# Sample values of a cross-attention in four column groups, and the third norm's squares folded on VectorE

**Profile.** The page is one execution under the profiler, slowest core; times in us unless marked ns, Lnnn a source line. Parts: engine busy times, 40 slices in busy tenths (PEclk is TensorE's granted clock), DMA queues, the critical chain, the costliest instruction groups (busy, mean ns, idle before and its releaser), DMA issues.

```text
span 433.8 us, 8528 instructions; the slowest of 8 cores (429.8 to 433.8 us)
## 1 busy us (share of the span) xinstructions
PE 420.3 (97%) x3539; PEld 392.7 (91%) x3539; DVE 220.5 (51%) x579; ACT 133.4 (31%) x280; POOL 40.0 (9%) x61
## 2 busy tenths in 40 slices
PE   8999999999998899999999999999999999999994
PEld 8899999999994587889999978899999999999993
DVE  1994965654857787446341354323533333333334
ACT  3437120028715576652123443200200000000012
POOL 0103000049010000390000000000000000000000
PEclk9999999999998999999999999979999999999998
DMA  7996946879973000008979755628688888888821
GB/s 197 313 315 73 273 103 158 262 220 277 262 242 108 2 2 2 4 2 284 316 230 280 221 178 190 222 71 274 199 295 290 293 288 293 283 286 280 296 85 51
DMA packets 26686, 86.95 MB, mean 200 GB/s; under 512 B 5005, under 2 KB 6873, under 8 KB 25736
## 3 DMA queue, kind: packets, MB, share of 16 engines
q1 hardware_dynamic: 23048, 74.81, 54.3%
q0 software_dynamic: 2480, 10.49, 8.9%
q10 hardware_dynamic: 1120, 1.11, 0.9%
HBM read 82.23 MB, written 3.64 MB: 198 GB/s over the span
## 4 chain that ended last, share of the span: by engine, by line
PE 91%; DVE 5%; issue 2%; ACT 1%; POOL 0%; DVEq 0%; POOLq 0%
PE ps L1045 19%; PE ps L538 12%; PE ps L567 10%; PE ps L1053 9%; PE ps L660 6%; PE ps L1005 5%; PE ps L949 5%; PE ps L804 3%; PE ps L544 2%; PE ps L813 2%; PE ps L714 2%; PE ps L700 2%; PE ps L622 2%; PE ps L1026 2%; PE ps L774 1%
## 5 line engine op out<-in xcount | busy, mean ns | idle before, releaser
L1045 PE MATMUL ps<-from_compression,weight_ring 128*128 128x134 f32 x704 | 84.3, 277 | 0.4 <-issue 0.4
L1045 PEld LDWEIGHTS ps<-from_compression,weight_ring 128*128 128x128 f32 x704 | 82.3, 189 | 0.6 <-issue 0.6
L1074 DVE TENSOR_TENSOR weights_low<-weight_ring,weights_high 128x1024 fp32r<-128x1024 f32 (+2 forms) x23 | 27.3, 1185 | 49.1 <-ACT weights_high L1569 46.9
L1053 PE MATMUL ps<-biases,weight_ring 128*128 128x134 f32 x352 | 43.6, 277 | 0.0
L1569 ACT ACTIVATE weights_high<-weight_ring 128x1024 fp32r<-128x1024 f32 (+2 forms) x25 | 25.6, 1028 | 56.1 <-PE ps L660 25.7
L1053 PEld LDWEIGHTS ps<-biases,weight_ring 128*128 128x128 f32 x352 | 41.7, 190 | 0.0
L1795 ACT ACTIVATE values<-values,small 128x134 f32<-128x134 f32 x22 | 9.0, 407 | 103.0 <-DVE values L1525 103.0
L1517 DVE TENSOR_TENSOR values<-ps,root 128x134 f32<-128x134 f32 x22 | 6.5, 298 | 53.3 <-PE ps L1045 53.2
L538 PE MATMUL ps<-from_compression,weight_ring 128*128 128x134 f32 x256 | 30.0, 278 | 0.0
L538 PEld LDWEIGHTS ps<-from_compression,weight_ring 128*128 128x128 f32 x256 | 29.7, 189 | 0.2 <-DVE from_compression L1442 0.2
L567 PE MATMUL ps<-tokens_high,weights_low 128*128 128x388 f32 (+2 forms) x80 | 22.4, 322 | 0.0
(11 more groups left out here) (355 smaller groups left out, 859.3 us busy)
## 6 DMA issues: line engine op xcount, KB each, us to landing
weight_ring<-in_w_up SPq DMA_DIRECT2D x22, 512.0 KB, 5.4
weight_ring<-in_w_gate SPq DMA_DIRECT2D x22, 512.0 KB, 5.3
weight_ring<-in_w_down SPq DMA_DIRECT2D x22, 512.0 KB, 5.5
weight_ring<-in_w_fm SPq DMA_DIRECT2D x12, 512.0 KB, 10.4
weight_ring<-in_w_mk SPq DMA_DIRECT2D x8, 512.0 KB, 9.9
weight_ring<-in_w_o SPq DMA_DIRECT2D x8, 512.0 KB, 7.0
weight_ring<-in_w_xq SPq DMA_DIRECT2D x8, 512.0 KB, 5.4
weight_ring<-in_w_mv SPq DMA_DIRECT2D x8, 512.0 KB, 5.2
```

The source lines that it names most:

```text
L1045: last = nc.tensor.matmul(bank[2 * s + j % 2][:, 0:NQ], w[:, k, :], HN[:, k, :], start=k == 0, stop=k == KD - 1)
L1053: last = nc.tensor.matmul(bank[4 + o // 2][:, NQ * (o % 2):NQ * (o % 2 + 1)], w[:, 0, P * o:P * (o + 1)], ACTS[(j - 1) % 3], start=j == 1 ...
L1074: tt(to, ring.at(i), high, ALU.subtract).then_inc(w_low_v, 1)
```

**Starting point.**

| what | value |
|---|---|
| measured time, median of 3 runs | 434.34 us (434.33 to 436.93) |
| the profiled execution's own time | 435.63 us |
| its span, slowest core (core 1) | 433.8 us |
| spans of cores 0 to 7 | 430.2, 433.8, 431.5, 429.8, 432.3, 432.6, 433.5, 432.2 us |
| TensorE busy, weight load busy | 97%, 91% of the span |
| VectorE, ScalarE busy | 51%, 31% |
| chain that ended last, TensorE's share | 91% |
| granted clock from 278 to 290 us, cores 0 to 7 | 0.86, 0.72, 0.86, 1.00, 0.73, 0.86, 0.72, 0.72 |
| folding of the second norm's squares on VectorE | 1.19 us for two adds and 0.30 us for one, 218.96 to 220.49 us |
| second norm's root on ScalarE to VectorE's reciprocal | reciprocal begins at 221.55 us |

**Reference program.**

```python
def _cross_attend(h, mk, mv, p):
    n, t = h.shape[:2]
    q = (h @ p['w_xq']).reshape(n, t, XA_HEADS, XA_HEAD_DIM)
    logits = jnp.einsum('nthd,nmhd->nhtm', q, mk).astype(jnp.float32) * XA_HEAD_DIM ** -0.5
    pr = jax.nn.softmax(logits, axis=-1).astype(mv.dtype)
    o = jnp.einsum('nhtm,nmhd->nthd', pr, mv).reshape(n, t, D_MODEL)
    return o @ p['w_xo']

def _conv_ffn(h, prev, p):
    t = h.shape[1]
    a = h @ p['w_up']
    g = h @ p['w_gate']
    ext = jnp.concatenate([prev, a], axis=1)
    c = p['conv_b']
    for i in range(CONV_W):
        c = c + ext[:, i:i + t] * p['conv_w'][i]
    return (jax.nn.gelu(c) * g) @ p['w_down'], ext[:, t:]
...
    x = x + _cross_attend(_rmsnorm(x, p['g_xa']), mem_k, mem_v, p)
    f, conv_new = _conv_ffn(_rmsnorm(x, p['g_ffn']), conv_prev, p)
    x = x + f
```

**Patch.** The sample's 16 small products with the values as weights become 8 products with the probabilities as weights (32 columns, one group of 32 columns for each head) and the values as a moving tile of 256 columns, into one PSUM bank. VectorE copies that result out, two transposes on TensorE turn it back to features on partitions, and VectorE copies the 4 sample columns of all 8 pieces into place. TensorE waits for the prompt's values in two halves instead of all at once. For the third norm VectorE adds the eight pieces of squares to one (the function `fold`, which the first two norms use already), and one product with the ones takes the place of eight; it now stands behind the first gate product instead of behind the first up product.

```diff
@@ -287,6 +287,7 @@
         PX = vv[:, 1072:1072 + 1536].rearrange("p (x m) -> p x m", x=6)
         PXO = raw[:, 0:8 * (HALO + OWN)].rearrange("p (x t n) -> p x t n", x=XH, t=2)
         PXS = raw[:, 8 * (HALO + OWN):8 * (HALO + OWN) + 2 * P].rearrange("p (t n) -> p t n", t=2)
+        XSO = fm_all[:, 2 * R:2 * R + 2 * P]
         EXT = [vv[:, 2700 + 136 * b:2836 + 136 * b] for b in range(2)]
         CT = [vv[:, 3000 + NQ * b:3000 + NQ * (b + 1)] for b in range(2)]
         GL = [vv[:, 3280 + NQ * b:3280 + NQ * (b + 1)] for b in range(2)]
@@ -331,6 +332,7 @@
         w_low_v, ws_came, xq_came, ident_came, u_scaled, rs_made, q_out, q_scaled = (S(n) for n in ("weights_low_made_v", "ws_came", "xq_came", "ident_came", "u_scaled", "rs_made", "queries_out", "queries_scaled"))
         v_out_a, v_out_d, v_turned, mem_folded = (S(n) for n in ("v_out_by_act", "v_out_by_dve", "v_turned", "mem_folded"))
         n_folded = S("norm_folded")
+        xs_done, xs_copied, xs_turned = S("sample_values_done"), S("sample_values_copied"), S("sample_values_turned")
         x_high_d, sq_half = S("x_high_by_dve"), S("squares_half")
         k_high, k_low, pe_made = S("keys_high"), S("keys_low"), S("pe_made")
         mem_high, mem_low = S("mem_high"), S("mem_low")
@@ -962,10 +964,8 @@
 
                 def sums(m):
 
-                    if m < 3:
-                        pe.wait_ge(n_sq, m + 1)
                     for k in range(KD):
-                        if m == 3 and k % 2 == 0:
+                        if k % 2 == 0:
                             pe.wait_ge(n_sq, m + 1 + k // 2)
                         last = nc.tensor.matmul(norm_bank(m)[:, 0:NQ], ones[:, :], SQ[:, k, :], start=k == 0, stop=k == KD - 1)
                     last.then_inc(n_sum, 1)
@@ -1014,20 +1014,26 @@
                             last.then_inc(x_turned, 1)
                 pe.wait_ge(x_copied, 3)
                 pe.wait_ge(smv_came, 16)
-                for mine in range(2):
-                    if mine:
-                        pe.wait_ge(mv_taken, 2)
-                        pe.wait_ge(mv_taken_a, 2)
-                    for c in range(KD):
-                        x, cols = c // 2, slice(P * c, P * (c + 1))
-                        to = bank[4 + c // 3][:, NQ * (c % 3):NQ * (c % 3 + 1)]
-                        for t in range(2):
-                            if mine:
-                                last = nc.tensor.matmul(to[:, Q_HALO:NQ], MV[:, t, cols], PXO[:, x, t, :], start=t == 0, stop=t == 1)
-                            else:
-                                nc.tensor.matmul(to[:, 0:TS], SMV[:, t, cols], PXS[:, t, 32 * x:32 * x + TS], start=t == 0, stop=t == 1)
-                        if mine and c in (2, 5, 7):
-                            last.then_inc(x_pv, 1)
+                for t in range(2):
+                    for x in range(XH):
+                        rows = slice(32 * x, 32 * x + 32)
+                        last = nc.tensor.matmul(bank[7][rows, 0:2 * P], PXS[:, t, rows], SMV[:, t, 2 * P * x:2 * P * (x + 1)], start=t == 0, stop=t == 1)
+                last.then_inc(xs_done, 1)
+                for c in range(KD):
+                    if c % 4 == 0:
+                        pe.wait_ge(mv_taken, 1 + c // 4)
+                        pe.wait_ge(mv_taken_a, 1 + c // 4)
+                    if c == 3:
+                        pe.wait_ge(xs_copied, 1)
+                        for i in range(2):
+                            last = nc.tensor.transpose(bank[7][:, P * (2 + i):P * (3 + i)], XSO[:, P * i:P * (i + 1)], ident[:, :])
+                        last.then_inc(xs_turned, 1)
+                    x, cols = c // 2, slice(P * c, P * (c + 1))
+                    to = bank[4 + c // 3][:, NQ * (c % 3):NQ * (c % 3 + 1)]
+                    for t in range(2):
+                        last = nc.tensor.matmul(to[:, Q_HALO:NQ], MV[:, t, cols], PXO[:, x, t, :], start=t == 0, stop=t == 1)
+                    if c in (2, 5, 7):
+                        last.then_inc(x_pv, 1)
                 products("xo", KD, lambda o: bank[o % 4][:, 0:NQ], OX, lambda o: pe.wait_ge(x_added, KD + o - 3) if o >= 4 else None,
                          lambda k: (x_o, k // 3 + 1))
 
@@ -1044,8 +1050,8 @@
                                     pe.wait_ge(gained, k + 1)
                                 last = nc.tensor.matmul(bank[2 * s + j % 2][:, 0:NQ], w[:, k, :], HN[:, k, :], start=k == 0, stop=k == KD - 1)
                             last.then_inc(ring.used, 1)
-                            if j == 0 and s == 0:
-                                sums(2)
+                            if j == 0 and s == 1:
+                                folded_sums(2)
                     if j:
                         w = ring.take(pe, at[f"down{j - 1}"])
                         pe.wait_ge(acts_made, j)
@@ -1500,11 +1506,16 @@
                 done(at["mv"] + KD - 1)
                 for h in range(2):
                     copy(MV[:, 0, 512 * h:512 * (h + 1)], bank[h][:, :]).then_inc(mv_taken, 1)
+                dve.wait_ge(xs_done, 1)
+                copy(XSO, bank[7][:, 0:2 * P]).then_inc(xs_copied, 1)
+                dve.wait_ge(xs_turned, 1)
+                copy(OX[:, :, 0:TS].rearrange("p (x i) n -> p i x n", i=2), bank[7][:, 2 * P:4 * P].rearrange("p (i x n) -> p i x n", i=2, x=XH)[:, :, :, 0:TS])
                 for b in range(3):
                     dve.wait_ge(x_pv, b + 1)
                     w = 3 if b < 2 else 2
-                    copy(OX[:, 3 * b:3 * b + w, :], bank[4 + b][:, 0:NQ * w].rearrange("p (c n) -> p c n", c=w)).then_inc(x_o, 1)
+                    copy(OX[:, 3 * b:3 * b + w, TS:], bank[4 + b][:, 0:NQ * w].rearrange("p (c n) -> p c n", c=w)[:, :, TS:]).then_inc(x_o, 1)
                 residual("xo", lambda o: bank[o % 4][:, 0:NQ], True)
+                fold(2)
                 dve.wait_ge(n_root, 3)
                 link(nc.vector.reciprocal(RN[:, 0, :], RN[:, 0, :]))
```

**Effect.** Run time went down by 1.0%.

The changed kernel took 430.96 us (median of 19 runs), the kernel before 435.18 us beside it. The ratio is 0.9896, with a 95% interval of 0.9879 to 0.9913: about 4.5 us faster (3.8 to 5.3), or 1.04%.

The account below looks back on a forecast made before the run. TensorE was taken to bound the kernel from value projection to MLP. The value stage's 10.4 us would become 5.2, the norm's part give about 0: 434.34 less 5.2 gives 429.1, so 429.3 with cores gaining less; range 427.8 to 431.8 us.

Parts of the forecast that it names:

- The outcome held as most likely: Whole kernel: faster by over 1%, chance 0.64, against 0.32 for within 1% and 0.04 for slower.
- the fall of the clock: Value stage: clock expected to stay at 2.4 GHz, the prompt's 32 instructions taking 3.7 us instead of 6.72.
- the sample's products at about 1.1 us: Value stage: 16 instructions formed like the sample's scores, starts within 0.7 us, about 1.1 us with their end.
- The predicted 5.2 us for the new stage: Value stage: both sets of products, the wait for values and the two turns take 5.2 us, 10.4 before.
- the first wait for the prompt's values: Value stage: TensorE waits some 0.2 us for the first half of the values, behind the sample's products.
- the 1.75 us freed on TensorE: Third norm: 2.00 us becomes 0.25, but the first down product waits for the activations: gain about 0.
- 0.1 to 0.2 was predicted: MLP start: sum and activations come about 0.1 to 0.2 us later relative to the first up product.
- the starting point: Whole kernel before the change: 434.34 us, from which the predicted gain was taken.
- the term for the slowest core, 5.2 us: Value stage on core 1: 5.2 us less, taken from 434.34 us to give 429.1.
- cores that lose less: Cores that lost less clock gain less, core 3 only about 2.4 us: forecast 429.3 instead of 429.1.
- The feared way to no gain: Clock still falls, from value-stage waits and idle before the first down product, 3 us each: 435.5 us; no separate chance.

**Why the prediction was right, and which term was off.**

The changed kernel took 430.96 us where 429.3 us was predicted (range 427.8 to 431.8), against 435.18 before. The outcome held as most likely, faster by over 1%, came by a hair: 1.04%, with an interval of 0.9 to 1.2%.

The main cause is the value stage, from the sample's first product with the cached values to the output projection: 10.45 us before and 4.91 us after on core 1, and 428.3 us of span instead of 433.8. Two things of about equal weight, within the noise of the runs, make it up.

- **Half clock that is gone.** The prediction said that with the short moving tiles the fall of the clock would go too. Before, 32 instructions with 4 moving columns kept TensorE busy on core 1 from 277.00 us on, the granted clock went to 0.50 (1.2 GHz) at about 280 us, and the prompt's 32 instructions behind them took 6.72 us, against 3.83 us on core 3, which kept its clock. With nothing changed but the sample's moving tiles, 128 columns instead of 4, the clock stayed at 1.00 on all eight cores, and the kernel took 432.71 us against 435.96 before, ratio 0.9932 (0.9903 to 0.9961). So about 3.0 us (1.7 to 4.2) are the clock alone. That the short tiles bring the fall is shown by the traces of all runs: with 4 columns seven of eight cores lost clock in this stage in each of two traces, and with 128 columns (two traces) or with the four column groups (four traces) the stage took the same time to 0.01 us on every core. Transfers reached 380 GB/s and more beside the short tiles and beside the wide ones, so they are not the cause. The Trainium skill, TensorE: Matmul & The Clock Gate (What's actually happening), says that the clock is set by how busy TensorE has been recently, and is half when it was idle. The trace agrees with the level of 0.50, but not with idleness as the profile counts it: TensorE was busy for 12.00 of the 12.00 us from 278 to 290 us.
- **Work that is gone.** The prediction put the sample's products at about 1.1 us; the 16 instructions in four column groups took 1.07 us where the 32 old ones took 3.63 at full clock (core 3). So this core, which never lost its clock, still went from 7.16 to 4.91 us. The predicted 5.2 us for the new stage was 0.3 too long: the products with the first wait for the prompt's values took 1.00 us and not 1.3. In one set of runs the changed kernel took 430.57 us and the one with wide tiles 432.71 us, about 2 us apart. The Trainium skill, TensorEngine Tiling (Array Packing), When to Use Tiling, recommends this very swap of the stationary and the streaming operand with column tiling where the moving side is narrow; the trace agrees with 1.07 us for four heads.
- **The norm's part.** The prediction said that the 1.75 us freed on TensorE would turn into a wait ahead of the first down product and give about 0. Freed were 1.6 us: with the eight products of the sum it took TensorE 1.84 us to reach the next gate product, with the one product 0.23 us. The down product began 9.25 us behind the first up product before and 9.04 after, with an idle time of 1.24 us that was not there: a gain of 0.21 us. It came from slack that the prediction passed over. Before, the down product began 0.58 us after its activations were made (311.38 to 311.96 us); after, the activations come 0.23 us later (0.1 to 0.2 was predicted), and the down product 0.14 us behind them. The wait is set by the sum's place behind the whole gate product: with the sum put behind the fourth step of that product, the down product came at 8.13 us and the wait fell to 0.33 us.
- **Where the prediction was too large.** It expected a gain of 5.0 us; the ratio gives 4.5 us. Of the 1.7 us between 429.3 and 430.96, 0.8 us is the starting point: the prediction counted from 434.34 us, the median of three runs, and the kernel before took 435.18 in the measurement. The rest is the term for the slowest core, 5.2 us: it came from core 1, and only 0.2 us was taken off for cores that lose less. The mechanism held; this size was off. The stage shrank by 5.54 us on core 1, 3.9 us on cores 0 and 5, and 2.25 us on core 3, and after the change the last core to end is one that was late before the stage. In the profile after, core 1 began the stage at 277.14 us, 2.4 to 2.9 us behind cores 2, 3, 5 and 6, and ended at 428.3 us, they at 425.4 to 425.9. A part of that may be clock lost elsewhere: from 135 to 155 us those four had 1.00, core 1 had 0.91, and so had core 0, which ended at 426.5. An estimate from the stage on each core before (1.6 us of lost clock on cores at 0.86, 3.3 at 0.72 or 0.73, none at 1.00) is a mean of 2.3 us of clock per core; with 2.2 us of work and 0.2 of the norm it is 4.7 us. In the second measurement of the changed kernel (430.57 against 435.96 us) the mean span of the eight cores fell by 4.1 us, and that of the slowest core by 4.9 us.

The feared way to no gain, a new fall of the clock from the wait ahead of the down product, did not come: the granted clock was 1.00 from 302 to 312 us with 8.76 of 10 us busy. The 435.5 us given for it does not follow from its own terms either: 434.34 less 2.2 of work and plus 3 of half clock is 435.1.

One thing stays open. In the set of runs with a granted clock of 0.81 in many stretches, the norm's part alone gave a ratio of 0.9951 (0.9925 to 0.9978), some 2.2 us instead of 0.2. Its trace shows the wait at 0.61 us on a core at 0.81 and 1.25 us on one at full clock, so part of the freed work may count there; how much was not told apart.

**What to carry to other kernels.**

A TensorE instruction with full weights and a handful of moving columns cost as much here as one with 128 (0.109 against 0.112 us), and a row of 32 of them cost the products behind it half their clock, which a busy share of 97% hides: read the granted clock beside the busy time, core by core. Where the moving side is that narrow, make it the stationary side, in column groups, if turning the result back is cheap (0.22 us of TensorE here). Before counting TensorE time that a change frees, follow the chain of the other engines to the next product that needs them: here it turned 1.6 us of freed products into 0.2 us, and moving the sum earlier in TensorE's order brought the down product another 0.9 us forward.

**What the runs showed of the hardware that was not expected.**

- Under products with four moving columns the clock fell for different lengths of time on the cores of one execution: the mean granted over 278 to 290 us was 0.72 or 0.73 on cores 1, 4, 6 and 7, 0.86 on cores 0, 2 and 5, and 1.00 on core 3, for the same instructions. In the run with the norm's part alone it was core 0 that kept 1.00. What decides this for a core is not shown. The time is that of the slowest core, and in this profile that was core 1, one of those that lost most.
- In one set of runs a third level was granted: 0.81 in many stretches, above all of the MLP, between stretches at 1.00. Windows of TensorE on core 1 in the run with the norm's part alone (from and to in us, length, busy time with the number of instructions, granted clock, share of the DMA engines, GB/s):

```profile
328.00:332.00 4.00, 4.00 (x32) 0.81 0.82 243
332.00:336.00 4.00, 4.00 (x32) 0.81 0.69 221
336.00:340.00 4.00, 4.00 (x36) 0.98 0.79 244
340.00:344.00 4.00, 4.00 (x37) 1.00 0.87 281
344.00:348.00 4.00, 4.00 (x31) 0.81 0.92 307
```

  The count of instructions follows it, 32 in 4 us at 0.81 and 37 at 1.00, and the kernel before took 455.72 us in this set instead of 435.96. The Trainium skill, TensorE: Matmul & The Clock Gate (Seeing it yourself), has a limiter at 13/16 of the clock while three or more cores of a die run dense matmuls; the level agrees with 0.81, but here it came and went within one dense stretch, and no trace of the other set shows it.
